# The sample rows' 16 experts taken during the dots of the last prompt tile, and their layer input third of five

### What is the reference?

```python
def peer(h, w_peer_q, peer_keys1, peer_keys2, peer_u, peer_v):
    ...
    def block_fn(args):
        xb, eb, gb = args
        u = peer_u[eb]
        act = jax.nn.gelu(jnp.einsum('thkd,td->thk', u, xb, preferred_element_type=jnp.float32))
        return jnp.einsum('thk,thkd->td', (gb * act).astype(xb.dtype), peer_v[eb])
    ...
def trunk(...):
        ...
        x = x + peer(rmsnorm(x, norm_ffn[i]), w_peer_q[i], peer_keys1[i], peer_keys2[i], peer_u[i], peer_v[i])
        pg = jax.nn.sigmoid(jnp.einsum('bld,de->ble', rmsnorm(x, norm_ple[i]), w_ple_gate[i]))
        x = x + pg * jnp.einsum('blc,cd->bld', p[i].astype(x.dtype), w_ple_proj[i])
    ...
    return rmsnorm(x, norm_final), kvs, jnp.stack(conv_out), jnp.stack(ssm_out)
```

### What does the change do?

The 16 sample u gathers move to behind the 48th u gather of tile 3, and the 16 sample v gathers to behind the 72nd v gather of tile 2. The sample dots, gelu and coefficients then run inside tile 3's dots (behind its third and fourth heads), and TensorE's `sample_values` behind value group 17 of tile 2. The order of the PLE becomes tiles 0, 1, samples, 2, 3; the PLE of the samples and of tile 2 is done between value groups of tile 3 (products behind groups 5 and 12), and the PLE of tile 1 is moved a head earlier on VectorE for its columns, output and end.

```diff
@@ -167,13 +167,16 @@
 SKEW = 40
 LATE = 16
 TOKENS = [32 * j + 8 * c + q for c in range(4) for q in range(8) for j in range(4)]
-V_ITEMS = [(n, k) for n in range(3) for k in range(P)] + [(3, k) for k in range(64)] + \
-    [(4, k) for k in range(TOPK)] + [(3, k) for k in range(64, P)]
+U_ITEMS = [(n, k) for n in range(3) for k in range(P)] + [(3, k) for k in range(48)] + \
+    [(4, k) for k in range(TOPK)] + [(3, k) for k in range(48, P)]
+U_PLACE = {key: i for i, key in enumerate(U_ITEMS)}
+V_ITEMS = [(n, k) for n in range(2) for k in range(P)] + [(2, k) for k in range(72)] + \
+    [(4, k) for k in range(TOPK)] + [(2, k) for k in range(72, P)] + [(3, k) for k in range(P)]
 V_PLACE = {key: i for i, key in enumerate(V_ITEMS)}
 
 
-PLE_ORDER = (0, 1, 2, 4, 3)
-PLE_HEADS = {2: (2, 3, 4, 6, 7), 3: (1, 2, 3, 5, 7)}
+PLE_ORDER = (0, 1, 4, 2, 3)
+PLE_HEADS = {2: (2, 3, 4, 6, 7), 3: (1, 2, 2, 4, 6)}
 
 
 REST = 6
@@ -258,12 +261,8 @@
     for k in range(P + LATE):
         order.append(("u", 2 * P + k))
         order += [("v", P + EARLY + i) for i in range(left * k // (P + LATE // 2), min(left, left * (k + 1) // (P + LATE // 2)))]
-    for k in range(LATE, P):
-        order.append(("u", 3 * P + k))
-        if k >= LATE:
-            order.append(("v", 2 * P + k - LATE))
-    for k in range(LATE):
-        order += [("u", N_U + k), ("v", 3 * P - LATE + k)]
+    for k in range(P):
+        order += [("u", 3 * P + LATE + k), ("v", 2 * P + k)]
     return order + [("v", i) for i in range(3 * P, len(V_ITEMS))]
 
 
@@ -277,7 +276,7 @@
 
 
     first_v, first_late = GATHERS.index(("v", 0)), GATHERS.index(("u", 2 * P))
-    last_u, end_u = GATHERS.index(("u", 2 * P - 1)), GATHERS.index(("u", N_U + TOPK - 1))
+    last_u, end_u = GATHERS.index(("u", 2 * P - 1)), GATHERS.index(("u", len(U_ITEMS) - 1))
     lent = GATHERS.index(("u", AFTER_ATT))
     used, count, plan = {}, {}, {}
     for at, key in enumerate(GATHERS):
@@ -1475,9 +1474,9 @@
                 return row_buf[b], row_in[b]
 
             def gather_u(i):
-                n, k = divmod(i, P)
+                n, k = U_ITEMS[i]
                 if k % TOPK == 0:
-                    pool.wait_ge(a["index_ready"], i // TOPK + 1)
+                    pool.wait_ge(a["index_ready"], 8 * n + k // TOPK + 1)
                 if k == P - 28 and n % 2 == 0:
 
                     pool.wait_ge(a["index_ready"], 8 * n + 8)
@@ -1488,8 +1487,9 @@
                 buf, arrived = take(("u", i))
                 gather("peer_u", index[n % 2][:, k:k + 1], buf, arrived)
 
-            def gather_us(k):
-                buf, arrived = take(("u", N_U + k))
+            def gather_us(i):
+                k = U_ITEMS[i][1]
+                buf, arrived = take(("u", i))
                 if k == 0:
                     pool.wait_ge(a["s_steps"], 1)
                 gather("peer_u", index_s[:, k:k + 1], buf[0:64], arrived)
@@ -1507,10 +1507,10 @@
             for what, i in GATHERS:
                 if what == "v":
                     gather_v(i)
-                elif i < N_U:
+                elif U_ITEMS[i][0] < 4:
                     gather_u(i)
                 else:
-                    gather_us(i - N_U)
+                    gather_us(i)
 
         @block.scalar
         def _(act):
@@ -1792,7 +1792,7 @@
                 nc.scalar.activation(gate_p[n % 2], gate_p[n % 2], ACT.Exp).then_inc(a["gate_exp"], 1)
 
             def gelu(n):
-                act.wait_ge(a["dot_done"], P * (n + 1))
+                act.wait_ge(a["dot_done"], U_PLACE[n, P - 1] + 1)
                 if n:
                     act.wait_ge(a["coef_ready"], n)
                 nc.scalar.activation(acts, dots[n % 2], ACT.Gelu_apprx_tanh).then_inc(a["acts_ready"], 1)
@@ -1907,23 +1907,31 @@
                 gelu(n)
                 if n == 2:
                     keep_hx(3)
-                if n == 3:
-                    act.wait_ge(a["dot_done"], N_U + TOPK)
-                    nc.scalar.activation(acts_s, dots_s, ACT.Gelu_apprx_tanh).then_inc(a["s_parts"], 1)
-                drain(n - 1)
+                drain(1 if n == 2 else 3)
                 keep_coefficients(n)
                 chunk(n, 0)
                 chunk(n, 1)
                 ple_square(n - 1)
-                chunk(n, 2)
-                ple_gates(n - 1)
-                chunk(n, 3)
-                ple_end(n - 1)
-            for place in (3, 4):
-                drain(place)
-                ple_square(place)
-                ple_gates(place)
-                ple_end(place)
+                if n == 2:
+                    chunk(n, 2)
+                    act.wait_ge(a["dot_done"], U_PLACE[4, TOPK - 1] + 1)
+                    nc.scalar.activation(acts_s, dots_s, ACT.Gelu_apprx_tanh).then_inc(a["s_parts"], 1)
+                    ple_gates(1)
+                    chunk(n, 3)
+                    drain(2)
+                    ple_end(1)
+                else:
+                    ple_gates(2)
+                    chunk(n, 2)
+                    ple_end(2)
+                    ple_square(3)
+                    ple_gates(3)
+                    chunk(n, 3)
+                    ple_end(3)
+            drain(4)
+            ple_square(4)
+            ple_gates(4)
+            ple_end(4)
 
         @block.vector
         def _(dve):
@@ -2324,7 +2332,7 @@
             def dots_of(n, h, quarters=range(4)):
                 for q in quarters:
                     for k in range(TOPK * h + 4 * q, TOPK * h + 4 * q + 4):
-                        i = P * n + k
+                        i = U_PLACE[n, k]
                         if k == 0 and n >= 2:
 
                             dve.wait_ge(a["acts_ready"], n - 1)
@@ -2467,6 +2475,21 @@
                 if h == end:
                     end_inverse(n - 2)
                     end_rows(n - 2)
+                if (n, h) == (3, 2):
+                    dve.wait_ge(a["ple_in"], 16 * 12)
+                    for k in range(TOPK):
+                        i = U_PLACE[4, k]
+                        b, arrived, _ = ROWS["u", i]
+                        dve.wait_ge(row_in[b], arrived)
+                        u = row_buf[b][0:64]
+                        nc.vector.tensor_tensor_reduce(u, u, hx_s8, 1.0, 0.0, ALU.mult, ALU.add,
+                                                       dots_s[:, k:k + 1]).then_inc(a["dot_done"], 1)
+                if (n, h) == (3, 3):
+                    dve.wait_ge(a["s_parts"], 3)
+                    link(nc.vector.tensor_tensor(coef_s, acts_s, gate_s, ALU.mult))
+                    nc.vector.tensor_tensor(coef_w, coef_s.unsqueeze(2).to_broadcast([64, TOPK, N_S]),
+                                            m.c(C_IND, 8, 64).unsqueeze(1).to_broadcast([64, TOPK, N_S]),
+                                            ALU.mult).then_inc(a["s_steps"], 1)
                 if (n, h) == (2, 2):
                     dve.wait_ge(a["s_parts"], 2)
                     link(nc.vector.tensor_reduce(stat[0:64, 40:41], gate_s, X_AXIS, ALU.add))
@@ -2477,26 +2500,7 @@
                     gate_values_of(n)
                     coefficients(n)
 
-            dve.wait_ge(a["ple_in"], 16 * 12)
-            for k in range(TOPK):
-                b, arrived, _ = ROWS["u", N_U + k]
-                dve.wait_ge(row_in[b], arrived)
-                u = row_buf[b][0:64]
-                nc.vector.tensor_tensor_reduce(u, u, hx_s8, 1.0, 0.0, ALU.mult, ALU.add,
-                                               dots_s[:, k:k + 1]).then_inc(a["dot_done"], 1)
-            dve.wait_ge(a["s_parts"], 3)
-            link(nc.vector.tensor_tensor(coef_s, acts_s, gate_s, ALU.mult))
-            nc.vector.tensor_tensor(coef_w, coef_s.unsqueeze(2).to_broadcast([64, TOPK, N_S]),
-                                    m.c(C_IND, 8, 64).unsqueeze(1).to_broadcast([64, TOPK, N_S]), ALU.mult).then_inc(
-                a["s_steps"], 1)
-            ple_add(2)
-            ple_inverse(2)
-            ple_scale(2)
-            ple_columns(2)
-            ple_out(2)
-            end_inverse(2)
-            end_rows(2)
-            for place in (3, 4):
+            for place in (2, 3, 4):
                 ple_add(place)
                 ple_inverse(place)
                 ple_scale(place)
@@ -2771,7 +2775,7 @@
             def value_rows(n, group):
 
                 if group == 0 and n:
-                    pe.wait_ge(a["acc_kept"], n)
+                    pe.wait_ge(a["acc_kept"], 4 if n == 3 else n)
                 if group % 8 == 0:
                     pe.wait_ge(a["chunk_ready"], 4 * n + group // 8 + 1)
                 where = [V_PLACE[n, 4 * group + j] for j in range(4)]
@@ -2870,20 +2874,21 @@
                     ple_turn(1)
                 if group == 11:
                     ple_products(1)
+                if group == 17:
+                    sample_values()
                 if group == 24:
+                    pe.wait_ge(a["acc_kept"], 3)
                     turn_index(3)
             turn_coefficients(3)
```

(10 more changed lines are left out.)

### Where does the old version spend its time?

One profiled execution on the slowest core, in us unless ns is written; L12 is line 12 of the kernel. 1 busy time (PEld: TensorE's weight loads), 2 busy tenths in 40 slices (PEclk: granted clock), 3 DMA queues, 4 the chain that ended last, 5 costly groups with the idle time before them and its releaser, 6 DMA issues.

```text
span 2788.2 us, 24314 instructions
## 1 busy us (share of the span) xinstructions
PE 1946.6 (70%) x8534; PEld 1150.2 (41%) x8534; DVE 1485.6 (53%) x3349; ACT 481.4 (17%) x1274; POOL 1184.6 (42%) x1195
## 2 busy tenths in 40 slices
PE   7988999869989996488766766995224235333886
PEld 3444776558666555466533534563001001000212
DVE  3344267741138778679766533032898976643001
ACT  1223155531011223133311100011000100000001
POOL 2011011100005435434356565546577776777662
PEclk9997799979999996789887878997567567566987
DMA  6545255533339777757678998999999999999993
GB/s 223 211 140 181 98 188 193 197 129 139 147 133 373 270 258 270 287 183 245 216 288 289 373 359 324 413 382 370 385 398 410 407 409 390 409 385 334 361 384 133
DMA packets 189848, 786.63 MB, mean 282 GB/s; under 512 B 22336, under 2 KB 26624, under 8 KB 178464
## 3 DMA queue, kind: packets, MB, share of 16 engines
q0 software_dynamic: 161408, 588.44, 57.1%
q1 hardware_dynamic: 17296, 173.98, 16.4%
q10 hardware_dynamic: 11024, 22.66, 2.2%
HBM read 757.41 MB, written 27.59 MB: 282 GB/s over the span
## 4 chain that ended last, share of the span: by engine, by line
PE 37%; DVE 17%; DMA 13%; POOL 12%; issue 6%; ACT 3%; ACTq 0%; POOLq 0%; DVEq 0%
PE bank L2536 14%; POOL mem L1462 12%; DMA mem<-in_peer_v,mem 8%; DVE mem L2335 7%; PE bank L2786 5%; PE bank L778 4%; DMA mem<-in_peer_u,mem 4%; PE bank L2556 3%; PE bank L2706 2%; PE pair L2833 2%; DVE mem L1987 2%; PE bank L2798 1%; PE bank L796 1%; PE bank L829 1%; PE pair L2613 1%
## 5 line engine op out<-in xcount | busy, mean ns | idle before, releaser
L1462 POOL DMA_INDIRECT mem<-in_peer_u,mem x528 | 579.5, 1098 | 741.4 <-DVE mem L2335 370.2
L2786 PE MATMUL bank<-mem 128*32 128x512 f32 x2048 | 362.7, 848 | 569.6 <-DMA mem<-in_peer_v,mem 568.3
L1462 POOL DMA_INDIRECT mem<-in_peer_v,mem x528 | 520.0, 985 | 291.3 <-issue 146.2
L2536 PE MATMUL bank<-mem 128*128 128x264 f32 (+1 forms) x2688 | 622.2, 392 | 12.1 <-DVE mem L2005 10.5
L2536 PEld LDWEIGHTS bank<-mem 128*128 128x128 f32 x2688 | 521.0, 195 | 123.3 <-issue 28.2
L2786 PEld LDWEIGHTS bank<-mem 128*32 128x32 f32 x2048 | 76.1, 136 | 808.7 <-issue 806.7
L2335 DVE CUSTOM_DVE_ANT_0 mem<-mem,pair 128x1024 f32<-128x1024 f32 x256 | 302.2, 1217 | 164.3 <-DMA mem<-in_peer_u,mem 127.6
L2335 DVE CUSTOM_DVE_ANT_1 mem<-mem 128x1024 f32<-128x1024 f32 x256 | 301.2, 1222 | 86.7 <-DMA mem<-in_peer_u,mem 84.1
L778 PE MATMUL bank<-mem 128*128 128x512 f32 x576 | 264.1, 616 | 2.2 <-DVE mem L664 1.2
L778 PEld LDWEIGHTS bank<-mem 128*128 128x128 f32 x576 | 113.5, 201 | 142.6 <-issue 141.5
L2556 PE MATMUL bank<-mem 128*128 128x512 f32 x256 | 118.2, 616 | 0.0
(11 more groups left out here) (334 smaller groups left out, 2215.7 us busy)
## 6 DMA issues: line engine op xcount, KB each, us to landing
mem<-in_stream SPq DMA_DIRECT2D x74, 2048.0 KB, 8.7
mem<-in_peer_u,mem POOLq DMA_INDIRECT x528, 7.8
mem<-in_peer_v,mem POOLq DMA_INDIRECT x528, 9.3
mem<-in_cache POOLq DMA_DIRECT2D x32, 256.0 KB, 5.1
mem<-in_state_ssm POOLq DMA_DIRECT2D x16, 512.0 KB, 5.5
mem<-bc_spill POOLq DMA_DIRECT2D x8, 1024.0 KB, 5.1
out_ssm_sample<-mem POOLq DMA_DIRECT2D x16, 512.0 KB, 5.0
out_kv<-mem ACTq DMA_DIRECT2D x9, 512.0 KB, 9.8
```

The costliest lines, as they stand in the source:

```text
L1462: nc.gpsimd.indirect_dma_start(buf, None, ins[table], bass.IndirectOffsetOnAxis(idx, 0)).then_inc(arrived, 16)
L2536: last = nc.tensor.matmul(out[:, cols], w[:, width * k + P * t:width * k + P * t + P], src[:, k, cols], start=(k == 0), stop=(k == n_k - 1))
L2786: last = nc.tensor.matmul(acc[half][32 * j:32 * j + 32, :], wide[(group // 8) % 2][:, at:at + 32], row_buf[ROWS["v", i][0]][:, 512 * half: ...
```

### How long did it take before?

| | |
|---|---|
| median of 3 runs | 2803.74 us |
| lowest, highest | 2803.71, 2810.31 us |
| profiled execution: its own time | 2789.95 us |
| profiled execution: its span | 2788.2 us |
| busy: PE, DVE, POOL, ACT | 70%, 53%, 42%, 17% of the span |
| DMA | 786.63 MB, mean 282 GB/s |
| gathers (POOL L1462) | 528 of u rows, 528 of v rows; mean 1098 and 985 ns |

### What was predicted before the run?

Behind 2190 us the stream of gathers was taken to set the pace, GpSimd and transfers about equally the limit in tile 3's dots. Terms 0.6 - 1.6 - 4 + 2, about -3 us, gave 2800 us, range 2787 to 2812.

### What happened to the run time?

The edit hardly moved the run time (+0.4%).

The changed kernel takes 2812.97 us (median of 21 runs) where the kernel before took 2802.34 (21 runs): a ratio of 1.004, 95% interval 1.0024 to 1.0055. It is slower by 0.4%, and the predicted 2800 us was 13 us too low, the upper end of the range 1 us. The profiled execution took 2806.55 us, with a span of 2804.7 (2788.2 before). The two spans differ by 16.5 us, more than the medians' 10.6, as single executions scatter by over 10 us: the profiles tell where time went, the medians how much.

A forecast was written before the change was run, and what follows sets the result against it.

The forecast's parts named there:

- The change removes no gather and no byte: Whole kernel: gathers and bytes stay the same; 16 sample v gathers in the tail are only exchanged for 16 full ones.
- In the dots it saves about 1.6 us: Dots of tile 3: sample v gathers replace 16 full ones, saving 16 x 2 x (1.29 - 1.24) us.
- The stretch of the sample u rows is slow because of small gathers beside the sample dots: Sample u rows, 39 gathers in 56 us at 285 GB/s: expected to move along unchanged, no term in the sum.
- In the dots TensorE has room: Dots: TensorE busy 116.32 of 310 us, sample rows coming slower than it uses them; no cost put in the sum.
- The two stops of GpSimd at the PLE products: Tail: both stops stay, 11.07 and 8.86 us; the second may shrink to about 5 us, -4 in the sum.
- The longer queue at the end: Tail end: without a late stop the last gather finds a longer queue, giving back 2 us in the sum.
- The way named for a slower end: Tile 1's PLE products hold tile 2's value buffers some 11 us longer, stopping all gathers: 2815 us; slower by over 0.3%: chance 0.16.
- The -3 us of the whole sum: Whole kernel: the terms 0.6 - 1.6 - 4 + 2, about -3 us, called no change that counts.

### Why was the prediction wrong?

The main cause: the change set 16 v gathers of 64 rows between full gathers of 128, and a gather that lands in partitions 0 to 63 slows the transfers beside it (254 GB/s in the mix, 409 with full gathers alone, the DMA engines full in both). With those 16 v gathers spread over every second partition, and nothing else altered, the changed kernel took 2802.0 us and not 2813.0; the kernel before took 2804.8 beside it (ratio 0.9997, 0.998 to 1.0014).

- "The change removes no gather and no byte", so that the transfers cost the same: this is the step that failed. Bytes were kept; the rate at which they move was not. A pair of a 64-row v gather and a full u gather took 786 KB / 254 GB/s = 3.1 us, longer than a pair of two full ones (2.56 us). Before, the 16 sample v gathers followed each other at about 209 GB/s, 1.25 us each, close to the 1.20 in which GpSimd started them. An estimate by these rates: before, 16 full pairs and the run, 41.0 + 20.1 = 61.1 us; after, 16 mixed pairs and 16 full v gathers in the tail, 49.5 + 20.5 = 70.0 us. The difference of 8.9 us is near the measured 10.6; what shows the cause is the run with spread v gathers, not this sum.
- "In the dots it saves about 1.6 us", the term for the exchange of sample and full v gathers: mis-signed. The run with spread v gathers puts the cost of the v gathers as they stood at about 11 us. The term was counted in GpSimd's issue times, but GpSimd was not the limit there. A row that the prediction had before it showed it, for small u gathers among full v gathers: 285 GB/s with a DMA share of 1.04 is a set of full engines that move little, not of engines that wait.
- "The stretch of the sample u rows is slow because of small gathers beside the sample dots" and moves along unchanged: that it moves along at about no cost is borne out (with only the sample u rows moved the kernel took 2806.6 us, ratio 1.0004, with a stop of its own in it), though GpSimd took 11.2 us more there than over the full gathers that stood there before; the kernel before lost about 6 us at its own sample u gathers (45.9 us for 32 gathers, 39.7 at 1.24 us each). The dots are not its reason: with their second operand in PSUM, GpSimd's gathers beside them fell from 1.74 to 0.90 us and the kernel still took 2811.4 us. The landing in half of the partitions is: spreading the u gathers as well brought the changed kernel from 2802.0 to 2789.1 us.
- "In the dots TensorE has room", and the sample rows come slower than it uses them: that failed too. The 64 sample products, 27.63 us in the tail at a granted clock of 0.99, took 54 us in the dots at 0.50, and the last 52 of them ran 44.54 us on end, so that the rows waited for TensorE. The sum had nothing for it. It can hardly have cost much: with the v gathers spread the products took 54.78 us, GpSimd lost 2.5 us behind them, and the time was that of the kernel before.
- The tail came as forecast. The two stops of GpSimd at the PLE products fell from 11.07 + 8.86 to 10.12 + 4.25 us, by 5.6 where 4 were expected. The longer queue at the end gave 4.4 us back where 2 were expected: from the last gather's issue to the last value group it was 10.9 us (2750.93 to 2761.79) after 6.4 (2739.16 to 2745.58).
- The way named for a slower end, tile 1's PLE products holding tile 2's value buffers, did not come about: over the 16 gathers beside them GpSimd took 26.8 us after and 27.1 before. The loss came ahead of that and behind it.
- The -3 us of the whole sum is neither shown nor refuted: with both kinds of sample gathers spread, the new order took 2789.1 us and the old one 2788.2, ratios to the kernel before that overlap.

The Trainium skill says, on the page "SBUF — State Buffer", section "Door 1: The DMA port swizzle (why `[64,N]` ≈ `[32,N]`)", that partitions 0 to 63 reach only half of the ports through which transfers enter SBUF, about 218 GB/s at most. The trace agrees where the sample gathers ran alone (about 209 GB/s), and the spread gathers, whose rows lie on both halves, agree too (the mix went at 321 GB/s with the DMA engines 91 to 93% busy, and at 254 with full engines before). The Trainium skill says on the same page, section "Who interferes with whom", that a VectorE instruction with two SBUF inputs contends with a GpSimd instruction that reads SBUF. That the gathers fell from 1.74 to 0.90 us with one input in PSUM agrees with it, if a gather counts as such an instruction, which no run here tests; the time did not hang on it.

### What carries over to other kernels?

Read GB/s and the DMA share together: a share of 1.0 at a low rate was here a slow kind of transfer, and set among fast ones it slowed those too. Let a gather of 64 rows land on both halves of the partitions (every second one), or keep such gathers together where something else sets the pace; here even 128-row gathers in their place, with twice the bytes, took 2790.8 us and not 2813.0. The runs with spread rows leave the dots and products reading partitions 0 to 63, so what it costs to compute on rows placed so is not known. Before a reordering is called neutral because it keeps the bytes, look at what each transfer will have beside it in its new place.

### What did the runs show of the hardware?

- A 64-row gather into partitions 0 to 63 took as long as a 128-row one when alone (about 209 against 409 GB/s), and more than that in a mix: 3.1 us to a pair against 2.56.
- The same 64 rows in partitions 0, 2, 4 and so on took the queue off its limit: 321 GB/s at GpSimd's pace with a share of 0.93, landings in 5.0 us and not 18.6. Two edited lines gave the kernel before 17 us in this test; a kernel that also computes on rows placed so was not tried.
- A gather that GpSimd issues beside a VectorE dot with both operands in SBUF took 1.74 us in place of 0.90, and with the transfers as the limit this cost nothing that the runs can tell (2811.4 us without it, 2813.0 with it).
